# Gate projections 34 to 39 of a hybrid decoder's mixer as three products of split parts

### What is the reference?

```python
h = _rmsnorm(x, P['norm1_g'][l])
p = h @ P['w_in'][l]
yA, dbuf = _conformer_conv(p[..., OFF_GLU:OFF_QKV], ...)      # 31 taps, layer norm, silu, projection
yB, qbuf, S = _gated_deltanet(p[..., OFF_QKV:OFF_Z], ...)     # chunked gated delta rule
merged = (jax.nn.sigmoid(p[..., OFF_GATE_A:OFF_GATE_B]) * yA
          + jax.nn.sigmoid(p[..., OFF_GATE_B:N_IN]) * yB)
x = x + merged @ P['w_o'][l]
```

### Which lines change?

Projections 34 to 39 leave `PLAIN`. Their high parts follow the gates 7 to 12 on ScalarE, by the same rule as those before them, three projections ahead. Their low parts are put between steps of VectorE: 34 and 35 within and behind the taps 19 to 26, 36 behind the last taps, 37 behind the sample rows' mask, 38 behind the centring of the layer norm, 39 behind its normalization.

```diff
-PLAIN = {0, 1, 34, 35, 36, 37, 38, 39}
+PLAIN = {0, 1}
...
                         A(gs[:, t, :], psum[:, (GATE_AT + t) % 4, 0:T], ACT.Sigmoid).then_inc(act_evac, 1)
-                        if GATE_AT + t + LEAD < min(i for i in PLAIN if i > 1):
+                        if GATE_AT + t + LEAD < N_PROJ:
                             high_part(section, GATE_AT + t + LEAD)
...
                     if cc == 0:
                         V.tensor_copy(work[:, 3, 0:512], psum[:, 5, :]).then_inc(os_taken, 1)
-                        conv_taps(19, 27)
+                        conv_taps(19, 23)
+                        low_part(section, 34)
+                        conv_taps(23, 27)
+                        low_part(section, 35)
...
                 conv_taps(29, DW)
+                low_part(section, 36)
                 dve.wait_ge(samp_tr, l + 1)
...
                 V.tensor_tensor(vmask, rows32[:, 0, :].rearrange("p (a d) -> p a d", a=1).broadcast_to([P, U, P]), bc(own_row), ALU.mult).then_inc(samp_vm, 1)
+                low_part(section, 37)
...
                     V.scalar_tensor_tensor(c[:, j, :], psum[:, 6, 0:T], -1.0 / (CT * P), c[:, j, :], ALU.mult, ALU.add).then_inc(ln_cen, 1)
+                low_part(section, 38)
                 dve.wait_ge(ln_rms, l + 1)
...
                     V.tensor_tensor(c[:, j, :], c[:, j, :], rstd[:, :], ALU.mult).then_inc(ln_norm, 1)
 
+                low_part(section, 39)
                 dve.wait_ge(rows_spread, 3 * l + 3)
```

### Where does the old version spend its time?

The page is one execution under the profiler, slowest core; times in us unless marked ns, Lnnn a source line. Parts: engine busy times, 40 slices in busy tenths (PEclk is TensorE's granted clock), DMA queues, the critical chain, the costliest instruction groups (busy, mean ns, idle before and its releaser), DMA issues.

```text
span 1678.5 us, 30842 instructions
## 1 busy us (share of the span) xinstructions
PE 1587.9 (95%) x10899; PEld 1432.0 (85%) x10899; DVE 1212.1 (72%) x1740; ACT 943.5 (56%) x1299; POOL 37.1 (2%) x53
## 2 busy tenths in 40 slices
PE   6998999899998998899879999999999999999995
PEld 4988977799986988886779899897979889797984
DVE  4777855554202687874449898998989899898984
ACT  4632242444202543242247788888878787887873
POOL 0000001000000000000030000000000000000000
PEclk9999899999999999989979999999999999999998
DMA  6531124856444552113639999999999999999990
GB/s 266 178 93 51 51 86 167 312 185 179 136 146 160 188 133 63 63 53 108 235 115 349 370 356 359 351 369 364 348 371 358 355 350 371 357 345 384 350 357 38
DMA packets 108453, 397.39 MB, mean 237 GB/s; under 512 B 13553, under 2 KB 13600, under 8 KB 107616
## 3 DMA queue, kind: packets, MB, share of 16 engines
q1 hardware_dynamic: 103888, 375.15, 63.1%
q0 software_dynamic: 4496, 21.28, 3.6%
HBM read 380.94 MB, written 16.43 MB: 237 GB/s over the span
## 4 chain that ended last, share of the span: by engine, by line
PE 87%; DVE 8%; ACT 3%; issue 1%; DMA 1%; SPq 0%; DVEq 0%; ACTq 0%; POOL 0%
PE psum L1282 60%; PE psum L1528 5%; PE psum L1315 3%; PE psum L1493 2%; PE psum L1495 2%; DVE w_lo L812 2%; PE psum L1388 1%; PE psum L1395 1%; PE psum L1452 1%; DVE qkv L882 1%; PE psum L1399 1%; ACT w_hi L537 1%; DVE c L913 1%; PE psum L1502 1%; PE psum L1628 1%
## 5 line engine op out<-in xcount | busy, mean ns | idle before, releaser
L1282 PE MATMUL psum<-w_hi,h_hi 128*96 128x256 f32 x1408 | 400.5, 284 | 5.4 <-DVE w_lo L1230 5.2
L1282 PE MATMUL psum<-w_hi,h_lo 128*96 128x256 f32 x1408 | 395.0, 281 | 0.0
L1282 PE MATMUL psum<-w_lo,h_hi 128*96 128x256 f32 x1408 | 394.2, 280 | 0.0
L1230 DVE TENSOR_TENSOR w_lo<-ring,w_hi 128x1024 fp32r<-128x1024 f32 x288 | 345.1, 1220 | 46.5 <-ACT w_hi L771 45.4
L771 ACT ACTIVATE w_hi<-ring 128x1024 fp32r<-128x1024 f32 x288 | 302.1, 1056 | 37.9 <-PE psum L1282 29.5
L1282 PE MATMUL psum<-hid_hi,w_hi 128*128 128x264 f32 x992 | 290.1, 292 | 7.9 <-DVE hid_lo L818 6.1
L1282 PE MATMUL psum<-hid_lo,w_hi 128*128 128x264 f32 x992 | 285.2, 288 | 0.0
L1282 PE MATMUL psum<-hid_hi,w_lo 128*128 128x264 f32 x992 | 284.9, 287 | 0.0
L1230 DVE TENSOR_TENSOR w_lo<-early,w_hi 128x1024 fp32r<-128x1024 f32 x192 | 231.2, 1221 | 17.1 <-ACT w_hi L771 16.6
L1282 PEld LDWEIGHTS psum<-w_hi,h_hi 128*96 128x96 f32 x1408 | 228.6, 162 | 7.4 <-DVE w_lo L1230 6.9
L1282 PEld LDWEIGHTS psum<-w_hi,h_lo 128*96 128x96 f32 x1408 | 228.9, 163 | 0.0
(11 more groups left out here) (301 smaller groups left out, 1954.2 us busy)
## 6 DMA issues: line engine op xcount, KB each, us to landing
ring<-in_w_exp SPq DMA_DIRECT2D x288, 512.0 KB, 5.4
early<-in_w_exp SPq DMA_DIRECT2D x192, 512.0 KB, 5.3
ring<-in_w_mixer SPq DMA_DIRECT2D x112, 512.0 KB, 3.5
ring<-in_w_ffn SPq DMA_DIRECT2D x66, 512.0 KB, 3.5
qkv<-in_w_exp SPq DMA_DIRECT2D x48, 512.0 KB, 5.6
h_rows<-work POOLq DMA_DIRECT2D x12, 480.0 KB, 13.8
early<-in_s POOLq DMA_DIRECT2D x2, 2048.0 KB, 7.9
out_ss<-early POOLq DMA_DIRECT2D x2, 2048.0 KB, 8.9
```

What stands on the lines that cost most here:

```text
L1230: V.tensor_tensor(w_lo[:, buffer_x(u), :], slot_x(u % RING_X), w_hi[:, buffer_x(u), :], ALU.subtract).then_inc(lo_done, 1)
L1282: last = M(out, lhs[x], rhs[w], start=(start and n == 0), stop=(stop and n == 2))
```

### How long did it take before?

| what | value |
|---|---|
| median of 3 runs (lowest to highest) | 1680.89 us (1677.15 to 1683.06) |
| the profiled execution: its own time, its span | 1680.35 us, 1678.5 us |
| granted TensorE clock, mean | 0.969 |
| busy: TensorE, VectorE, ScalarE, GpSimd | 95%, 72%, 56%, 2% of the span |
| chain that ended last: TensorE, VectorE, ScalarE | 87%, 8%, 3% of the span |
| line 1282 (the split products) in that chain | 60% of the span |
| line 1315 (the plain projections) in that chain | 3% of the span |

### What was expected?

TensorE, almost back to back at each mixer's end, was taken to set the time; 7.9 us saved less waits left about 3.2 us a layer: 1680.9 - 6.4 = 1674.5 us, range 1670.5 to 1680.0.

### Faster or slower?

Change in run time: -0.34%.

| | before | with the change |
|---|---|---|
| median of 20 runs (lowest to highest) | 1681.45 us (1677.15 to 1683.67) | 1674.11 us (1671.63 to 1679.77) |
| the profiled execution: its own time, its span | 1680.35 us, 1678.5 us | 1672.15 us, 1670.3 us |
| granted TensorE clock, mean, of the profiled execution | 0.969 | 0.967 |
| busy: TensorE, VectorE, ScalarE | 95%, 72%, 56% | 95%, 73%, 57% |

The ratio of the times is 0.9966, with a 95% interval of 0.9956 to 0.9977: 5.7 us (3.9 to 7.4) of 1681 us. The two profiled executions are 8.2 us apart, more than the ratio gives: of the changed kernel's 20 runs 13 lie at 1671.6 to 1674.4 us with a mean granted clock of 0.966 to 0.968, the profiled one among them, and 7 at 1679.1 to 1679.8 us with 0.962 or 0.963.

What follows compares the result with a forecast made beforehand.

Steps and rivals of the forecast that it cites:

- The main cause: End of each mixer: three products remove 0.66 us of TensorE time from each of six projections in two layers, 7.9 us.
- That VectorE has the room: End of each mixer: VectorE waits for TensorE, so six low parts a layer, 1.22 us each, go mostly into idle time.
- The wait at the sample rows: Low parts of 2.44 us overrun idle times of 1.00 and 0.83 us by about 0.6 us; TensorE waits 0.2 to 0.4.
- The wait for the layer norm's squares: Reciprocal and centring end no earlier, while TensorE has saved about 2 us, so it waits some 0.5 to 1 us.
- Low parts 38 and 39 in idle time: 38 falls into VectorE's 4.24 us wait for the root; 39 follows the normalization during projection 37 or 38.
- The sum: Over both layers: savings less the waits leave about 3.2 us a layer, 6.4 us in all, giving 1674.5 us.
- The strongest way to the other side: All twelve low parts on the layer norm's chain: 14.6 us against 7.9, 1687.6 us; slower by over 0.3%: 0.07.

### Why was the prediction right, and where its steps failed?

The prediction was 1674.5 us, 6.4 us less than before; the median is 1674.11 us, 7.3 us less, and the ratio 0.9966 (0.9956 to 0.9977). It had the main cause right, and two of its steps, the waits that it took off the gain, were wrong.

**The main cause: TensorE's time in the twelve projections, 0.66 us each.** The prediction took a plain projection at 3.56 us and one as three products at 2.90 us, which makes 7.9 us. In the traces TensorE's lead over the kernel before grows by 0.65 to 0.67 us with each of the projections 34 to 39, 3.95 us in each layer. With the products alone changed, on parts that lay there already, the end of the mixer took 28.76 us instead of 32.70 us, as with the whole change (28.75 us), and the kernel 1675.97 us (ratio 0.9954, 0.9937 to 0.9971). With the parts made but the products plain it took 1683.14 us (ratio 1.0000, 0.9986 to 1.0014). So the parts' ScalarE and VectorE work costs nothing, and ring slots that are free earlier give nothing. Outside the end of the mixer the traces show one more gain, which the prediction does not have: the feed-forward part of layer 0 takes 0.7 us less wherever the parts are made, by a link that is not shown.

The Trainium skill, on its page FP8 and Floating Point Precision, section TensorE Precision Notes, has true float32 as four passes through the array; this case's trace comes near that, with 3.56 / 8 = 0.445 us for a plain matmul of 264 columns against 0.121 us for one of the three products, 3.7 times as much.

**That VectorE has the room: right, and it is nearly the whole room.** VectorE's waits at the end of the mixer in layer 1, before the change (what waited, for what, total, number, longest):

```profile
DVE rstd L1073 <- ACT rstd L706: 4.2, 1, 4.2
DVE work L1068 <- ACT work L701: 2.4, 1, 2.4
DVE qkv L1079 <- PE psum L1354: 1.7, 1, 1.7
DVE work L1043 <- PE psum L1438: 1.0, 1, 1.0
DVE work L1034 <- PE psum L1424: 1.0, 1, 1.0
DVE qkv L1040 <- PE psum L1434: 0.8, 1, 0.8
DVE work L1047 <- PE psum L1438: 0.2, 1, 0.2
```

and after it:

```profile
DVE rstd L1079 <- ACT rstd L706: 1.3, 1, 1.3
```

11.3 us of waiting became 1.3 us. Six low parts of 1.22 us and a stretch that is 3.95 us shorter make 11.3 us together; the missing 1.3 us came off the wait for the merge behind it (9.09 us before, 7.78 us after). With each low part computed twice TensorE waited 0.3, 0.4 and 2.0 us at the end of layer 0's mixer, its clock fell behind the longest of these waits, the stretch from the output of chunk 2 to the merge took 4.65 us more, and the kernel 1685.80 us (ratio 1.0020, 1.0010 to 1.0029).

**The wait at the sample rows, 0.2 to 0.4 us a layer: wrong, there was none.** The prediction let 2.44 us of low parts run against waits of 1.00 and 0.83 us, so that 0.6 us of delay was left for the sample rows. Next to none was. In layer 1, where TensorE leads by 4.63 us at this place, VectorE's first copy followed TensorE 1.11 us later than before, the second 0.19 us, and the sample rows 0.03 us: the step behind a low part starts 1.14 us after it, not 1.22 us, which is 0.16 us less for two, and a further wait of 0.20 us stood behind the second copy. In layer 0 the two waits were longer, 1.32 and 1.78 us. Beside that the chain had spare time at its end. The rows in layer 1 before the change, VectorE's last step and TensorE coming for it, and TensorE with the change:

```profile
735.17 0.21 DVE L1060 TENSOR_TENSOR qkv<-small 128x32 f32<-128x32 f32 x1
736.23 0.27 PE L1460 MATMUL psum<-consts,work 128*128 128x128 f32 x1
...
730.94 0.27 PE L1467 MATMUL psum<-consts,work 128*128 128x128 f32 x1
```

Before the change the sample rows were ready at 735.38 us, 0.85 us ahead of TensorE. With the change they were ready at 730.78 us, 0.16 us ahead of it: the spare time took up the 0.66 us that projection 34 saves.

**The wait for the layer norm's squares, 0.5 to 1 us a layer: wrong, there was none.** The prediction had the squares no earlier than before and TensorE 2 us earlier. That was nearly so, but the step left out the spare time between the two. The squares of layer 0 before and with the change:

```profile
228.13 1.44 ACT L704 ACTIVATE work<-c 128x264 f32<-128x264 f32 x4 [2.14 <-DVE c L1071]
227.86 1.44 ACT L704 ACTIVATE work<-c 128x264 f32<-128x264 f32 x4 [2.39 <-DVE c L1076]
```

Their sum on TensorE needs only the first of the four to start, as ScalarE makes a square every 0.34 us and TensorE's matmul on one takes 0.44 us. Before, the first was done at 228.55 us and TensorE came at 230.85 us, 2.30 us later. With the change it was done at 228.28 us, in time for TensorE at 228.81 us: of the spare time 0.53 us is left. The squares themselves came 0.27 us earlier, as the reciprocal ahead of them no longer waited 2.40 us for its root, but followed the low part at once.

**Low parts 38 and 39 in idle time: right.** The wait for the layer norm's root shrank from 4.24 to 1.32 us, and the output norm was done at 238.3 us, ahead of the merge at 242.11 us.

**The sum.** The prediction's gain of 3.2 us a layer takes the two waits at their lower ends, 0.7 us together; at their middles, 0.3 and 0.75 us, they leave 2.9 us a layer and 5.8 us in all. The failed steps took 1.5 us off the gain that the traces do not. That the forecast lies near the measured time all the same is luck: the runs' ratio gives 5.7 us (3.9 to 7.4) where the two traces give 8.2 us. The traces point to the granted clock: the sample states' 64 small matmuls ahead of this stretch took 10.5 to 10.8 us in both layers of the traces of the kernel before and of the changed one, but 13.65 us in both layers with the parts made and the products plain, and in layer 0 with the products alone. But with dense products in their place the two kernels still lay only 6.7 us apart, with clocks that differ in their traces too, and why the mean gain stays below 7.9 us is open. The strongest way to the other side, all twelve low parts on the chain through the layer norm, did not happen: they cost 0.

### What carries over to other kernels?

Where an engine runs back to back, a cheaper form of its work is worth its full difference, tile by tile, as long as the preparation fits between the waits of the others: add up those waits place by place first, and include the spare time at the end of each chain, where the busy engine comes for the result (here 0.85 and 2.30 us). A sum over several pieces waits for its first piece only, if each later one is made faster than it is consumed. After such a change look at what is left of the waits, here 1.3 of 11.3 us: the next piece of work put there is paid for. A wait can cost the busy engine more than its length: behind one of 2.0 us the clock fell, and that cost 1.75 us more.

### What did the runs show of the hardware?

The 64 matmuls of the sample states (128 x 2 outputs each, float32) took 10.5 to 10.8 us in some layers and 13.65 us in others, with the same steps around them. The difference is when the granted clock fell to half. In the trace of the kernel before it was 0.75 at 196 to 200 us and 0.50 from there to 208 us, and the matmuls took 10.79 us; with the parts made and the products plain it was 0.50 from 196 to 212 us, and they took 13.65 us. Ahead of both falls TensorE had waited about 2.3 us for VectorE and then run float32 matmuls of 128 x 128 outputs; it was busy all through the half clock, and the clock rose again in the projection behind. With dense products of 264 columns in the place of the small ones the clock stood at 1.00 from 200 to 236 us in layer 0, with the change and without it. That TensorE has these two levels, 1.2 and 2.4 GHz, is what the Trainium skill's page TensorE: Matmul & The Clock Gate, section What's actually happening, states; the traces here agree, with 0.50 and 1.00 in every stretch of 4 us into which no change falls. Less expected was a fall in one trace, of the changed kernel with the dense products: 0.82 from 238 to 239 us, 0.50 from there to 242 us, in projections 38 and 39, behind the spread of the roots, eight matmul records on only 4 of the 128 rows. TensorE had been busy without a gap in every stretch of 4 us from 216 us on.
